# Down weights of a mixture of experts moved from the SyncE queue to the GpSimd queue, and an earlier request for the second expert pair

### What is the reference?

```python
for e in range(N_EXPERTS):                       # 16
    he = jax.nn.silu(t @ w_gate[e]) * (t @ w_up[e])   # 1024 -> 256
    out = out + gates[:, e:e + 1] * (he @ w_down[e])  # 256 -> 1024
```

### What does the change do?

The down weights are issued by GpSimd: pair 0 and pair 1 ahead of the scatter (pair 0 of layer 1 ahead of the second norm), and the two of each later group after the slot tiles of the group before it. One slot tile per group is requested ahead of them. In layer 1 half of the second pair's gate and up weights is requested once the transposes of the output projection's input are done, instead of after the first slot tile.

```diff
--- before.py
+++ after.py
@@ -492,32 +492,22 @@
                         sp.wait_ge(s_gu_used[b], m - 1)
                     expert_gu(l, 2 * q + e, gu[j][e], b, s_gu[j][b])
 
-            def load_dn(l, q):
-                m = PAIRS * l + q
-                j = m % 2
-                if q >= 2:
-                    sp.wait_ge(s_dn_used, m - 1)
-                for e in range(2):
-                    sp.dma_start(dn[j][e], dram["moe_w_down"][l, 2 * q + e].rearrange("(p f) n -> p f n", f=2)).then_inc(s_dn[j], 16)
-
             def load_experts(l):
 
 
+                if l == DEPTH - 1:
+                    sp.wait_ge(s_oT_ps, 2 * before(l + 1, NQ))
+                    load_gu(l, 1, 1)
                 sp.wait_ge(s_out_ps, 2 * before(l + 1, NQ))
                 load_gu(l, 0, 1)
-                sp.wait_ge(s_ada_part, ada_by_experts[l])
-                load_dn(l, 0)
                 load_gu(l, 1, 0)
-                sp.wait_ge(s_oT_ps, 2 * before(l + 1, NQ))
-                sp.wait_ge(s_mod, mod_at[(l + 1, 0, 4, 0)] if l + 1 < DEPTH else len(mods))
-                sp.wait_ge(s_x1, 2 * before(l + 1, NQ))
-                sp.wait_ge(s_slot[0], 16 * (N_GROUPS * l + 1))
-                load_gu(l, 1, 1)
-                load_dn(l, 1)
+                if l < DEPTH - 1:
+                    sp.wait_ge(s_mod, mod_at[(l + 1, 0, 4, 0)])
+                    sp.wait_ge(s_slot[0], 16 * (N_GROUPS * l + 1))
+                    load_gu(l, 1, 1)
                 for q in range(2, PAIRS):
                     load_gu(l, q, 0)
                     load_gu(l, q, 1)
-                    load_dn(l, q)
                 sp.wait_ge(s_flags, l + 1)
                 over = sp.value_load(flags[0:1, 4:5], min_val=0, max_val=1)
                 with sp.If(over > 0):
@@ -2167,9 +2157,29 @@
                         h = h_tok[:, i % 2, :]
                         G.tensor_tensor(h, h, mod[:, SHIFT_Q, (t - 1) // 2, :], ALU.add).then_inc(s_h, 1)
 
+            def load_dn(l, q):
+                m = PAIRS * l + q
+                j = m % 2
+                if q >= 2:
+                    pool.wait_ge(s_dn_used, m - 1)
+                for e in range(2):
+                    pool.dma_start(dn[j][e], dram["moe_w_down"][l, 2 * q + e].rearrange("(p f) n -> p f n", f=2)).then_inc(s_dn[j], 16)
+
+            def load_slot(l, g, v):
+                gg = N_GROUPS * l + g
+                if gg:
+                    pool.wait_ge(s_turned_ps[v], 2 * gg)
+                    pool.wait_ge(s_slot[v], 16 * gg)
+                r0 = (2 * g + v // 2) * 2 * P + v % 2 * P
+                pool.dma_start(slot_tok[:, v, :], slots[r0:r0 + P, :]).then_inc(s_slot[v], 16)
+
             def dispatch(l):
 
-
+                if l < DEPTH - 1:
+                    pool.wait_ge(s_ada_part, ada_by_experts[l])
+                    load_dn(l, 0)
+                pool.wait_ge(s_x1, 2 * before(l + 1, NQ))
+                load_dn(l, 1)
                 pool.wait_ge(s_gates, l + 1)
                 pool.wait_ge(s_filled, 16 * (SLOTS // P))
                 for t in range(NQ[l]):
@@ -2178,14 +2188,17 @@
                                                 in_=h2[:, t, :], in_offset=None).then_inc(s_scattered, 16)
 
                 pool.wait_ge(s_scattered, 32 * before(l + 1, NQ))
-                for g in range(N_GROUPS):
-                    for v in (0, 1, 3, 2):
-                        gg = N_GROUPS * l + g
-                        if gg:
-                            pool.wait_ge(s_turned_ps[v], 2 * gg)
-                            pool.wait_ge(s_slot[v], 16 * gg)
-                        r0 = (2 * g + v // 2) * 2 * P + v % 2 * P
-                        pool.dma_start(slot_tok[:, v, :], slots[r0:r0 + P, :]).then_inc(s_slot[v], 16)
+                for v in (0, 1, 3, 2):
+                    load_slot(l, 0, v)
+                load_slot(l, 1, 0)
+                for g in range(1, N_GROUPS):
+                    for v in (1, 3, 2):
+                        load_slot(l, g, v)
+                    if g + 1 < N_GROUPS:
+                        load_slot(l, g + 1, 0)
+                    load_dn(l, 2 * g)
+                    load_dn(l, 2 * g + 1)
+
                 for v in range(4):
                     pool.wait_ge(s_slot[v], 16 * N_GROUPS * (l + 1))
                 for c in range(2):
```

### What does the profiler show before the change?

How to read it: one execution, slowest core, us unless ns; L and a number is a source line. 1 busy time by engine, 2 the same in 40 slices (tenths; PEclk the granted TensorE clock), 3 DMA queues, 4 the chain that set the end, 5 groups by cost and what they waited for, 6 DMA issues and landing times. The chain is left out here.

```text
span 1173.3 us, 10684 instructions
## 1 busy us (share of the span) xinstructions
PE 946.2 (81%) x4044; PEld 476.0 (41%) x4044; DVE 372.2 (32%) x714; ACT 205.6 (18%) x422; POOL 136.2 (12%) x206
## 2 busy tenths in 40 slices
PE   4699998878998976899869708998888946986780
PEld 1355555455643453333323206665444432332230
DVE  1400187255733234112101064047254241201013
ACT  0210212333211010010000122022531010010001
POOL 1500100003300003000000053011012011000002
PEclk9899999886999977999889958997979966988996
DMA  8912489000934556759797643244028076589973
GB/s 305 351 72 72 176 337 357 2 1 1 324 126 162 215 215 238 267 216 413 274 397 293 225 146 106 88 169 155 1 74 303 1 285 252 215 340 402 395 286 137
DMA packets 84706, 246.19 MB, mean 210 GB/s; under 512 B 6769, under 2 KB 17649, under 8 KB 80289
## 3 DMA queue, kind: packets, MB, share of 16 engines
q1 hardware_dynamic: 72688, 203.21, 46.5%
q0 software_dynamic: 8064, 29.36, 6.7%
q10 hardware_dynamic: 3888, 12.72, 2.8%
HBM read 213.30 MB, written 31.98 MB: 209 GB/s over the span
## 5 line engine op out<-in xcount | busy, mean ns | idle before, releaser
L1062 PE MATMUL ps<-wring,hT_buf 128*64 128x512 f32 x384 | 192.0, 645 | 6.0 <-DMA mla_buf<-in_moe_w_up 5.8
L703 PE MATMUL ps<-wring,hT_buf 128*128 128x384 f32 (+3 forms) x576 | 178.1, 469 | 0.0
L703 PEld LDWEIGHTS ps<-wring,hT_buf 128*128 128x128 f32 x576 | 107.9, 193 | 68.8 <-issue 7.9
L1062 PE MATMUL ps<-dec_buf,hT_buf 128*64 128x512 f32 x192 | 103.0, 691 | 23.2 <-DMA wring<-in_moe_w_up 20.1
L1062 PE MATMUL ps<-mla_buf,hT_buf 128*64 128x512 f32 x192 | 89.0, 600 | 0.0
L1991 DVE COPY hT_buf<-ps 128x512 f32<-128x512 f32 x48 | 33.2, 692 | 155.5 <-PE ps L1038 153.0
L1062 PEld LDWEIGHTS ps<-wring,hT_buf 128*64 128x64 f32 x384 | 52.9, 147 | 50.4 <-issue 46.1
L643 PE MATMUL ps<-wring,c_pad 128*32 128x512 f32 x384 | 52.0, 666 | 25.3 <-DMA wring<-in_ada_w 25.3
L1038 PE MATMUL ps<-ident,tokens 128*128 128x128 f32 x192 | 38.5, 330 | 38.5 <-DMA tokens<-slots 17.6
L1062 PEld LDWEIGHTS ps<-dec_buf,hT_buf 128*64 128x64 f32 x192 | 28.9, 158 | 86.1 <-issue 80.6
L1718 DVE SCALAR_TENSOR_TENSOR work<-work,conv_vec 128x512 f32<-128x512 f32 (+1 forms) x120 | 63.8, 610 | 0.0
(11 more groups left out here) (214 smaller groups left out, 1194.8 us busy)
## 6 DMA issues: line engine op xcount, KB each, us to landing
wring<-in_ada_w SPq DMA_DIRECT2D x24, 2048.0 KB, 8.6
wring<-in_moe_w_gate SPq DMA_DIRECT2D x32, 512.0 KB, 12.3
wring<-in_moe_w_up SPq DMA_DIRECT2D x32, 512.0 KB, 13.9
wring<-in_moe_w_down SPq DMA_DIRECT2D x16, 1024.0 KB, 10.5
tokens<-slots POOLq DMA_DIRECT2D x32, 512.0 KB, 7.0
tail_buf<-in_moe_w_down SPq DMA_DIRECT2D x16, 1024.0 KB, 8.8
wring<-in_w_in SPq DMA_DIRECT2D x8, 1536.0 KB, 11.6
slots<-work ACTq DMA_DIRECT2D x24, 512.0 KB, 6.3
```

The costliest lines, as they stand in the source:

```text
L703: last = T.matmul(ps[:, 4 + j % 2, cols], hT[:, k, tok(t)], w[:, k, cols], start=(k == 0), stop=(k == KD - 1))
L1062: last = T.matmul(ps[half, i % 2, :].rearrange("p (u n) -> p u n", u=2), slot_hT[:, v, kk, half], gu[m % 2][e][:, :, kk, :], start=(kk == ...
```

### How fast was the old version?

| what | before |
|---|---|
| median of 3 runs | 1167.2 us |
| profiled execution, its own time | 1175.1 us |
| span of the profile | 1173.3 us |
| PE busy | 946.2 us (81%) |
| mean granted clock of TensorE | 0.882 |
| DMA, bytes and mean rate | 246.19 MB, 210 GB/s |
| queue of SyncE (q1) | 203.21 MB |
| queue of GpSimd (q0) | 29.36 MB |
| PE waits for gate and up weights (L1062) | 20.1 us and 5.8 us |
| PE waits for slot tiles (L1038) | 17.6 us |

### What did the forecast say?

The prediction took the expert stage to be bound by a chain alternating between TensorE and the weight stream. Gains of 8 us (layer 1), 7 us (layer 0) and 0 us (early second pair) sum to 15 us: 1152 us, range 1145 to 1162.

### What happened to the run time?

Slower: a run takes 1.9% more time than it did.

The changed kernel took 1189.0 us (median of 4 runs, 1186.88 to 1193.06) beside 1168.16 us before: ratio 1.019, interval 1.0148 to 1.0231. It is 20.8 us slower. The profiled executions lie closer together (spans 1185.0 and 1173.3 us): that of before itself took 1175.1 us, more than any of its timed runs here.

A forecast was written before the change was run, and what follows sets the result against it.

The forecast's parts named there:

- The hole in the DMA traffic: Before the odd pair's weight stream: DMA engines nearly empty (54 GB/s in 1020 to 1030 us), about 8 us to be filled.
- The step that failed first: Layer 1, odd pair: TensorE's own work ends near 1043 us, the chain waits 18.18 us for weights, about 8 us gained.
- the 8 us: Layer 1 term: gate and up weights start at 1020 to 1024 us instead of 1030, saving about 8 us.
- 7 us: Layer 0 term: the same hole at 560 us, counted as 7 us since one more group there is bound by TensorE.
- The step that turned the sign: Expert stage after the odd pair: saturated rate and same bytes, so the 8 us stay to the end of the layer.
- The rival that the prediction named: Down weights' own queue takes half the DMA engines, slot tiles behind: 5 us up to twice a layer, about 1172 us; chance 0.05.
- The early request of the second pair: Layer 1's second pair requested earlier: its weights land before they are needed either way, 0 us.

### Why was the prediction wrong?

The experts go in pairs, an even and an odd one to a group; a pair has 4.2 MB of gate and up weights and 2.1 MB of down weights.

**What was right.** The prediction said that gate and up weights of the odd pair waited behind down weights on SyncE, and that taking these out would send them earlier. They went out 46.2 us after the first slot transpose of layer 1 (1023.31 against 977.08) instead of 57.1 us (1030.06 against 972.97), 10.9 us earlier. The hole in the DMA traffic ahead of them was real and was filled in part.

**The step that failed first.** The prediction put the end of TensorE's own work before the odd pair near 1043 us, and so took the 8 us for gain; it read the 18.18 us that the transfer of these weights takes on the chain as a wait. No row is given for the 1043. TensorE was at work until 1049.7 us: after 3.09 us in which it waited for nothing that the profile shows it did transposes and then 16 down products in 5.07 us, at a granted clock of 0.66 in 1040 to 1050. Its wait for the odd pair's weights was 1.86 us. The odd pair began 78.6 us after the first transpose before, and 75.3 us with the change: 3.3 us gained, not 8. Of these, 1.6 are the wait that is gone (1.86 to 0.28) and 1.7 are TensorE's own work, which ran shorter in that profile. In layer 0, where the prediction counted 7 us, the wait was 2.05 us. With SyncE's old waits put back in the changed kernel the time was 1188.5 us against 1189.0, and still TensorE did not wait for these weights: no gain from sending them early is seen.

**The step that turned the sign.** "After it the stage goes on at the saturated rate, with the same bytes, so the 8 us stay" treats the stage as one stream. It is a loop: the next even pair's buffer is released by the odd pair's first products, and from then on the even pair's first product waits for 3.1 MB of gate and up weights. What counts is which bytes pass between that release and their landing. From the odd pair's start to the even one's it took 21.4 us and 8.53 MB at one place in layer 1 before; now it takes 27.7 us and 10.13 MB, after a start with idle DMA engines. TensorE waits for an even pair's weights in three places in the run, and these waits went from 7.0, 7.9 and 5.2 us to 14.9, 14.2 and 14.6 us.

**The main cause of the 20.8 us** is that traffic which the chain does not wait for was moved in front of and beside the even pair's gate and up weights. Two things in GpSimd's program do it. Slot tiles of the next group stand behind down loads that wait for a release: three tiles slid from 1041 us to 1055 us. Held back in this way in the kernel before, with all weights left on SyncE, they alone made it 1174.7 us instead of 1167.3 and the three waits 31.0 us instead of 20.1. Put ahead of the second down load in the changed kernel, they brought it from 1189.0 to 1173.4 us. And down weights on the queue of GpSimd no longer pass behind the gate and up weights of SyncE's queue but beside them: with those of the even pairs back on SyncE the three waits fell from 43.2 to 31.1 us, at late slot tiles in both. The two work together. TensorE's waits for gate and up weights, of even and odd pairs, add up to 25.9 us before, 31.6 with the tiles late alone, 26.4 with the down weights on GpSimd's queue but the tiles ahead of the second down load, and 43.7 with both. Why they cost so much more together is not shown.

**A third loss that was not thought of**, about 5 us by the waits: the first down weights of layer 1 were requested ahead of the second norm, at 890 us, and delayed the norm weights by 4 us. The transposes waited 9.9 us instead of 4.8. With this load alone put back the wait for the norm weights fell from 9.8 to 5.5 us and the kernel took 1182.5 us.

**The rival that the prediction named** was close to what happened: down weights on a queue of their own take half of the engines, with slot tiles in their queue. It was priced at twice a layer less some gain, 1172 us, and given a chance of 5%. It counted only the down weights' 5 us; the tiles' 4 us and the norm weights were missing from its sum, and there was hardly any gain to set against them. By the runs the down weights' queue alone hardly costs anything (26.4 against 25.9 us of waits), and becomes dear with the late tiles. The Trainium skill, "DMA: Bandwidth & Descriptors", section "Queues, rings and completion order", says that each DMA engine goes round between the queues that have work, a packet at a time. By that rule, down weights that pass beside the gate and up weights delay these by up to the down weights' own transfer time, where behind them they delay them by nothing. The changed kernel agrees: from 1068 to 1079 us the queues of GpSimd and SyncE moved 491 and 487 packets. The same page of the Trainium skill, section "Issuing engines are not separate DMA queues", says that loads from several engines run on the same 16 DMA engines, and that issuing from more of them only saves the time of issuing. This case agrees: the second queue brought no more rate, 246.19 MB in both kernels at a mean of 210 and 208 GB/s.

**The early request of the second pair** was predicted at 0 us; alone in the kernel before it gave 1167.4 us against 1166.3, ratio 1.0019 with 1 inside its interval (0.9987 to 1.0051).

### What carries over to other kernels?

A wait that holds back a less urgent load may be what lets the urgent one have the DMA engines to itself: before moving a load to another queue, list for each wait of the chain the bytes that pass between the release of its buffer and its landing, before and after. A load with a wait placed ahead of others in an engine's program moves all of those too; here three slot tiles per group, held back alone, cost 7.4 us with every weight left on its old queue. Two such moves can cost more together than the sum of both, so price them together. And a hole in the DMA traffic is worth what the consumer waits behind it (1.86 us), not its own length (8 us).

### What did the runs show of the hardware that had not been expected?

With work in both queues, SyncE's queue got the smaller share of the bytes. The changed kernel's DMA view of 1068 to 1079 us, in which the rate never fell under 340 GB/s:

```profile
q0 software_dynamic: 491, 2.37, 52.0%
q1 hardware_dynamic: 487, 1.75, 39.0%
q10 hardware_dynamic: 144, 0.52, 11.6%
```

The packets are as many (491 and 487), but q0's are the longer ones, so GpSimd's queue moved 1.35 times the bytes. With SyncE's old waits put back in the changed kernel, 1066 to 1080 us read alike: 643 and 641 packets, 2.81 and 2.36 MB. An issue on SyncE also took long while many of its earlier loads were still under way (that these held it up is not shown): 7.25 us for one 512 KB request at 1061.78 us, where 0.43 us is usual, and 6.38 us for the norm weights at 892.83, 1.22 us before. SyncE's timeline of the changed kernel:

```profile
1061.40 0.33 SPq L483 DMA_DIRECT2D wring<-in_moe_w_gate  x1
1061.78 7.25 SPq L483 DMA_DIRECT2D wring<-in_moe_w_up  x1
```
